# Prompt attention of a hybrid decoder trunk: one query tile's heads taken in pairs for the turning and the value products

## What was changed

The unit of the turning and the value products becomes a pair w of units: the same query tile with two neighbouring j. A piece is now one 128-key block of one branch for both units and both groups (four turnings, always filling the bank), and a value product takes 256 columns in place of 128. The order of the tiles is new, and differs between the first and the second half. Score memory is placed by branch with a search for free room, freed at the last piece that reads it, and extends into the place of the normed input (xnT) for units 4 to 25, once its store has ended. The early gather of the sample's chunks into xnT moves from unit 16 to unit 28. Cut to its core:

```diff
 AT_RING, AT_LEAD, AT_GROUP, AT_SLOTS = 6912, 4, 4, 5
-AT_ORDER = (0, 4, 7, 1, 6, 2, 5, 3)
+AT_ORDER = ((0, 4, 7, 1, 6, 2, 5, 3), (7, 0, 6, 4, 5, 1, 3, 2))
 AT_SHORT_FIRST = (4, 5, 6)
+AT_SPARE, AT_INPUT = AT_RING + 2 * NP, AT_RING + 2 * NP + KC * TT
+AT_FIRST_INPUT, AT_LAST_INPUT = 4, 26
 
...
-        self.pieces, self.last_piece, self.first_of = [], [], []
-        for n in range(self.N):
-            blocks = [(n, br, t) for br in (1, 2, 0) for t in range(self.tiles(n, br))]
+        self.pieces, self.last_piece, self.first_of, self.last_of = [], [], [], {}
+        for w in range(self.N // 2):
             self.first_of.append(len(self.pieces))
-            for a in range(0, len(blocks), 2):
-                self.pieces.append(blocks[a:a + 2])
+            for br in (1, 2, 0):
+                self.pieces += [(w, br, t) for t in range(self.tiles(2 * w, br))]
+                self.last_of[w, br] = len(self.pieces) - 1
             self.last_piece.append(len(self.pieces) - 1)
...
-        while ready < self.N or queue or waiting:
+        while ready < self.N // 2 or queue or waiting:
...
-        self.place, self.freed, live, at = {}, {}, [], 0
-        size = AT_RING + 2 * NP
+        where = {e: p for p, e in enumerate(self.events)}
+        self.place, self.freed, taken, self.last_input = {}, {}, [], 0
         for n in range(self.N):
             for br in self.by_need(n):
+                first = where["S", self.first_step(n, br)]
+                last = self.last_of[n // 2, br]
                 for g in range(2):
                     w = self.width(n, br)
-                    if at < AT_RING < at + w:
-                        at = AT_RING
-                    if at + w > size:
-                        at = 0
-                    over = [m for m, a, b in live if a < at + w and at < b]
+                    held = [q for q in taken if where["T", q[2]] >= first]
+                    at = min(self.room(n, w, held), key=lambda a: (self.newest(a, w, taken), a))
+                    over = [q[2] for q in taken if q[0] < at + w and at < q[1]]
                     self.place[n, br, g] = at
                     self.freed[n, br, g] = max(over) if over else None
-                    live = [(m, a, b) for m, a, b in live if not (a < at + w and at < b)] + [(n, at, at + w)]
-                    at += w
-        where = {e: p for p, e in enumerate(self.events)}
-        for (n, br, g), m in self.freed.items():
-            first = min(s for s, parts in enumerate(self.steps) for part in parts if part[0] == n and part[1] == br)
-            assert m is None or where["T", self.last_piece[m]] < where["S", first], (n, br, g, m)
+                    taken = [q for q in taken if not (q[0] < at + w and at < q[1])] + [(at, at + w, last)]
+                    if at >= AT_SPARE:
+                        self.last_input = max(self.last_input, last)
+
+    def room(self, n, w, held):
+        zones = [(0, AT_RING), (AT_RING, AT_SPARE)]
+        if AT_FIRST_INPUT <= n < AT_LAST_INPUT:
+            zones.append((AT_SPARE, AT_INPUT))
+        found = []
+        for lo, hi in zones:
+            for at in [lo] + [q[1] for q in held if lo <= q[0] < hi]:
+                if at + w <= hi and not any(q[0] < at + w and at < q[1] for q in held):
+                    found.append(at)
+        return found
+
+    def newest(self, at, w, taken):
+        return max((q[2] for q in taken if q[0] < at + w and at < q[1]), default=-1)
...
     def turns(self, s, queue, waiting, ready):
-        while ready < self.N and self.last_step[ready] + AT_LEAD <= s:
+        while ready < self.N // 2 and self.last_step[2 * ready + 1] + AT_LEAD <= s:
             queue = queue + list(range(self.first_of[ready], self.last_piece[ready] + 1))
             ready += 1
         now = queue[:AT_GROUP + (len(queue) > 8)]
...
+    @staticmethod
+    def head(n):
+        return 2 * (n // (2 * NT)) + n % 2
+
+    @staticmethod
+    def tile(n):
+        return AT_ORDER[n // (2 * NT)][n // 2 % NT]
 
...
-EARLY_CHUNKS = 16
+EARLY_CHUNKS = 28
...
-        spare = k.kT[:, 0:2, :].rearrange("p a n -> p (a n)")
+        zones = ((0, probs), (AT_RING, k.kT[:, 0:2, :].rearrange("p a n -> p (a n)")),
+                 (AT_SPARE, k.xnT[:].rearrange("p a t -> p (a t)")))
...
             def turn(pc):
-                n = plan.pieces[pc][0][0]
-                pe.wait_ge(scaled, 6 * n + max(2 * (3, 1, 2)[br] for _, br, t in plan.pieces[pc]))
+                w, br, t = plan.pieces[pc]
+                m = NCMP if br == 0 else P
+                pe.wait_ge(scaled, 6 * (2 * w + 1) + 2 * (3, 1, 2)[br])
                 if pc >= 2:
                     pe.wait_ge(pt_v if pc % 2 else pt_a, (pc - 2) // 2 + 1)
-                for b, (n, br, t) in enumerate(plan.pieces[pc]):
-                    m = NCMP if br == 0 else P
-                    for g in range(2):
-                        last = nc.tensor.transpose(k.ps[0:m, 4 + pc % 2, (2 * b + g) * P:(2 * b + g + 1) * P],
-                                                   region(n, br, g, t * P, m), k.ident[:])
+                for g in range(2):
+                    for jj in range(2):
+                        last = nc.tensor.transpose(k.ps[0:m, 4 + pc % 2, (2 * g + jj) * P:(2 * g + jj + 1) * P],
+                                                   region(2 * w + jj, br, g, t * P, m), k.ident[:])
                 last.then_inc(pt_ps, 1)
 
             def values(pc):
-                n = plan.pieces[pc][0][0]
-                if pc == plan.first_of[n] and n >= 2:
-                    pe.wait_ge(gatedo, n - 1)
+                w, br, t = plan.pieces[pc]
+                m = NCMP if br == 0 else P
+                if pc == plan.first_of[w] and w >= 2:
+                    pe.wait_ge(gatedo, w - 1)
                 pe.wait_ge(pt_v if pc % 2 else pt_a, pc // 2 + 1)
-                for b, (n, br, t) in enumerate(plan.pieces[pc]):
-                    m = NCMP if br == 0 else P
-                    for g in range(2):
-                        at = (1 + 2 * br) * P + g * HD
-                        vals = k.vc[:, half(g)] if br == 0 else k.kvtok[:, plan.first_tile(n, br) + t, at:at + HD]
-                        last = nc.tensor.matmul(k.ps[half(g), 6 + n % 2, 0:P], vals,
-                                                pt[0:m, pc % NPT, (2 * b + g) * P:(2 * b + g + 1) * P],
-                                                start=(br == 1 and t == 0), stop=(br == 0))
+                for g in range(2):
+                    at = (1 + 2 * br) * P + g * HD
+                    vals = k.vc[:, half(g)] if br == 0 else k.kvtok[:, plan.first_tile(2 * w, br) + t, at:at + HD]
+                    last = nc.tensor.matmul(k.ps[half(g), 6 + w % 2, 0:2 * P], vals, pt[0:m, pc % NPT, 2 * g * P:2 * (g + 1) * P],
+                                            start=(br == 1 and t == 0), stop=(br == 0))
...
         def copied(pc):
-            m = NCMP if plan.pieces[pc][0][1] == 0 else P
-            w = 2 * P * len(plan.pieces[pc])
-            return pt[0:m, pc % NPT, 0:w], k.ps[0:m, 4 + pc % 2, 0:w]
+            m = NCMP if plan.pieces[pc][1] == 0 else P
+            return pt[0:m, pc % NPT, :], k.ps[0:m, 4 + pc % 2, :]
...
                         elif plan.freed[n, br, g] is not None:
-                            dve.wait_ge(pt_ps, plan.last_piece[plan.freed[n, br, g]] + 1)
+                            dve.wait_ge(pt_ps, plan.freed[n, br, g] + 1)
+                        if first and plan.place[n, br, g] >= AT_SPARE:
+                            dve.wait_ge(xn_out, 16)
...
-            def gate(n):
-                j, i = n // NT, AT_ORDER[n % NT]
-                dve.wait_ge(pvd, plan.last_piece[n] + 1)
-                dst = k.zgn[:, j, i * P:(i + 1) * P]
-                nc.vector.tensor_tensor(dst, k.ps[:, 6 + n % 2, 0:P], dst, ALU.mult).then_inc(gatedo, 1)
+            def gate(w):
+                j, i = plan.head(2 * w), plan.tile(2 * w)
+                dve.wait_ge(pvd, plan.last_piece[w] + 1)
+                dst = k.zgn[:, j:j + 2, i * P:(i + 1) * P]
+                nc.vector.tensor_tensor(dst, k.ps[:, 6 + w % 2, 0:2 * P].rearrange("p (a n) -> p a n", a=2), dst, ALU.mult
...
                 if n == EARLY_CHUNKS:
                     pool.wait_ge(xn_out, 16)
+                    pool.wait_ge(pt_ps, plan.last_input + 1)
                     for m in range(4):
```

More of the change, by code:

```diff
@@ L2117, in __init__ @@
         for n in range(self.N):
-            i = AT_ORDER[n % NT]
+            i = self.tile(n)
             full, rest = [], []
@@ L2183, in turns, with first_step @@
         return queue[len(now):], now, ready
+    def first_step(self, n, br):
+        return min(s for s, parts in enumerate(self.steps) for q in parts if q[:2] == (n, br))
     def by_need(self, n):
-        return sorted((1, 2, 0), key=lambda br: min(s for s, parts in enumerate(self.steps) for q in parts if q[:2] == (n, br)))
+        return sorted((1, 2, 0), key=lambda br: self.first_step(n, br))
```

(25 more changed lines are left out.)

## The computation

```python
def nsa_core(q, gates, q_pos, kc, vc, ks_blk, vs_blk, kw, vw, kw_pos):
    ...
    s_c = jnp.einsum('btgjd,bcgd->btgjc', qg, kc).astype(f32) - slopes[None, None, :, :, None] * c_dist[None, :, None, None, :]
    p_c = masked_softmax(s_c, c_mask[None, :, None, None, :])
    o_c = jnp.einsum('btgjc,bcgd->btgjd', p_c, vc)
    ...
    p_s = masked_softmax(s_s.reshape(b, tq, N_KV, hg, nk * SEL_BLOCK), (s_dist >= 0).reshape(b, tq, N_KV, 1, nk * SEL_BLOCK))
    o_s = jnp.einsum('btgjm,btgmd->btgjd', p_s, v_g.reshape(b, tq, N_KV, nk * SEL_BLOCK, HEAD_DIM))
    ...
    p_w = masked_softmax(s_w, w_mask[None, :, None, None, :])
    o_w = jnp.einsum('btgjl,blgd->btgjd', p_w, vw)
    g = gates.reshape(b, tq, N_BRANCH, N_KV, hg)[..., None]
    o = g[:, :, 0] * o_c + g[:, :, 1] * o_s + g[:, :, 2] * o_w
    return o.reshape(b, tq, D_N).astype(q.dtype)
```

## Baseline

| what | us |
| --- | --- |
| time, median of three runs (1677.68 to 1682.85) | 1679.1 |
| the profiled execution's own time | 1680.46 |
| its span | 1678.7 |
| PE busy in the span | 1624.0 |
| DVE (VectorE) busy | 854.6 |
| ACT (ScalarE) busy | 576.9 |
| POOL (GpSimd) busy | 396.6 |
| first score product of the attention | at 668.39 |
| last value product of the attention | at 911.3 |

### Profiler output for the unedited kernel

How to read it: one execution, slowest core, us unless ns; L and a number is a source line. 1 busy time by engine, 2 the same in 40 slices (tenths; PEclk the granted TensorE clock), 3 DMA queues, 4 the chain that set the end, 5 groups by cost and what they waited for, 6 DMA issues and landing times. The chain is left out here.

```text
span 1678.7 us, 45635 instructions
## 1 busy us (share of the span) xinstructions
PE 1624.0 (97%) x20051; PEld 1163.1 (69%) x20051; DVE 854.6 (51%) x1790; ACT 576.9 (34%) x1244; POOL 396.6 (24%) x455
## 2 busy tenths in 40 slices
PE   8999999999999999999999999999999999999997
PEld 6788777777777555676767889766578888445443
DVE  3433456556555354776776664541152465624344
ACT  5221344454533213666663111223312211102444
POOL 0212223333331130556444220223100032000120
PEclk9999999999999999999999999999999999999999
DMA  5112000100101314712001976468611420700001
GB/s 168 38 50 57 3 17 17 29 17 16 29 17 35 89 32 101 231 74 86 18 2 62 309 286 208 144 144 193 156 26 25 142 60 1 277 0 1 26 25 50
DMA packets 111450, 136.81 MB, mean 82 GB/s; under 512 B 42940, under 2 KB 93829, under 8 KB 106046
## 3 DMA queue, kind: packets, MB, share of 16 engines
q1 hardware_dynamic: 102002, 84.61, 17.3%
q0 software_dynamic: 9216, 49.29, 9.4%
q10 hardware_dynamic: 36, 0.01, 0.0%
HBM read 121.28 MB, written 17.15 MB: 82 GB/s over the span
## 5 line engine op out<-in xcount | busy, mean ns | idle before, releaser
L1265 PE MATMUL ps<-xnT,rw_side_w 64*64 64x344 f32 x2304 | 219.3, 459 | 1.6 <-issue 0.9
L1265 PEld LDWEIGHTS ps<-xnT,rw_side_w 64*64 64x64 f32 x2304 | 98.1, 135 | 33.6 <-issue 12.9
L2733 PE MATMUL ps<-xnT,zT 128*128 128x344 f32 x384 | 120.1, 457 | 0.0
L2447 POOL TENSOR_SCALAR probs<-probs,row_sums,gates 128x63 f32<-128x63 f32 (+6 forms) x148 | 95.6, 662 | 94.8 <-DVE row_sums L2403 94.3
L2733 PEld LDWEIGHTS ps<-xnT,zT 128*128 128x128 f32 x384 | 69.5, 190 | 33.1 <-issue 3.4
L2352 ACT ACTIVATE probs<-probs,neg_max 128x63 f32<-128x63 f32 (+6 forms) x148 | 87.5, 595 | 0.0
L2325 PE MATMUL ps<-probsT,kvtok 128*64 128x128 f32 x1056 | 75.3, 280 | 0.0
L2298 PE MATMUL ps<-kT,zT 64*128 64x512 f32 (+3 forms) x384 | 72.0, 485 | 2.5 <-DVE neg_max L2393 1.6
L2368 ACT ACTIVATE probsT<-ps 128x512 f32<-128x512 f32 (+1 forms) x80 | 45.9, 574 | 82.3 <-PE ps L2311 82.3
L3443 POOL TENSOR_TENSOR mT<-mT,gate_n 128x258 f32<-128x258 f32 x28 | 23.7, 854 | 211.7 <-DVE gate_n L3406 211.7
L2311 PE MATMUL ps<-ident,probs 128*128 128x128 f32 (+1 forms) x460 | 68.1, 279 | 4.8 <-DVE probsT L2424 3.2
(11 more groups left out here) (625 smaller groups left out, 3584.5 us busy)
## 6 DMA issues: line engine op xcount, KB each, us to landing
w_z<-in_w_in_dram SPq DMA_DIRECT2D x13, 512.0 KB, 5.0
xnT_kept<-xnT SPq DMA_DIRECT2D x1, 4128.0 KB
x_tok<-in_x_prompt_dram SPq DMA_DIRECT2D x8, 512.0 KB
rw_side_w<-in_w_in_dram SPq DMA_DIRECT2D x16, 256.0 KB, 3.3
zT<-in_w_in_dram SPq DMA_DIRECT2D x8, 512.0 KB
ring_k<-in_w_in_dram SPq DMA_DIRECT2D x8, 512.0 KB, 5.3
w_out<-in_w_out_dram SPq DMA_DIRECT2D x1, 4096.0 KB
h_tok<-in_x_prompt_dram SPq DMA_DIRECT2D x8, 512.0 KB, 8.3
```

The source lines that it names most:

```text
L1265: last = nc.tensor.matmul(k.ps[half(f), bank, 0:CG], w.side[half(e), g // 3 % 2, c, half(f)], k.xnT[half(e), c, third(g)], start=(phase == ...
L2447: nc.gpsimd.tensor_scalar(every, every, ls[:, at:at + 1], k.gates[:, i, gate:gate + 1], ALU.mult, ALU.mult).then_inc(scaled, 1)
L2733: ins = self.nc.tensor.matmul(self.k.ps[:, self.banks[n % nb], 0:CG], self.w[:, t % 2, c, :], self.k.xnT[:, c, g * CG:(g + 1) * CG], start ...
```

## On the chip

The edit cost 0.90% of the run time.

The changed kernel takes 1697.6 us (median of five runs, 1694.9 to 1706.1), where the kernel before took 1682.9 us in the runs beside it: a ratio of 1.0090 (95% interval 1.0057 to 1.0122). It is slower by 0.9%, about 15 us. The profiled execution of after is the slowest of the five; in it the granted clock averages 0.66 from 1080 to 1120 us, in a stage that the change doesn't touch.

A forecast was written before the change was run, and what follows sets the result against it. PE was taken to bound the attention, with about 10 us idle. Wider products 5, full pieces 4 and GpSimd waits 4, minus 5 for rounds without new pieces, gave 8 us less: 1671 us, range 1662 to 1680.

The forecast's parts named there:

- the one that gave GpSimd longer to scale: In the attention, one branch for two units before the next gives GpSimd longer; 4 of 11.7 us turning waits come back.
- Rounds in which the queue has no new pieces: In the attention, eleven of 44 rounds lack new pieces; four or five lose about 1.2 us to masking, 5 us back.
- The wider products: Attention's value products, half as many at twice the columns: each of 74 groups saves 0.06 us, about 5 us.
- Full pieces: In the attention, always full pieces replace half-full last ones in 24 of 32 units, saving roughly 0.2 us each, about 4 us.
- The way to a slower kernel that the prediction named: In attention, eleven rounds each lose 1.2 us, third-tile masking stands some 8 us: about 1687 us; slower by over 0.3%: 0.12.

## Afterwards

### Why the prediction was wrong

Forecast were 8 us less, 1671 us; measured were 1697.6 us against 1682.9 us, about 15 us more. In the attention's trace the change brings 14.6 us of new waits of PE and 7.2 us of lost clock, and, by the difference, spares 4.6 us of work.

The main cause is the pairing: with the pairing alone undone, and the new order, memory and gather kept, the kernel came to 1.0018 of the time before (0.9998 to 1.0038), from 1.0090 (1.0057 to 1.0122). A pair does two things. Its pieces are queued later and in larger bunches, and each of its turnings waits until the second of its two units is scaled. PE's waits for GpSimd went from 2.9 to 11.0 us, single ones up to 2.3 us. With most of that scaling left out and all else kept, the paired kernel took 1686.8 us, 1.0009 of the kernel before (0.9978 to 1.0040). By its trace, though, the attention still took 10.4 us more than before, out of 17.2: by the traces the scaling carries two fifths of the loss, by the times nearly all, and its exact share stays open.

- The step that failed, in its sign, is the one that gave GpSimd longer to scale and took 4 us back for it: PE waited 8.1 us more for GpSimd. Two things were wrong in it. Going through one branch for both units may give the later branches more time, which no run shows, but the first branch of a pair is asked for as soon as the pair is queued, and for both units. At 811.66 us the turning had stood 2.34 us for a 1024-wide scaling of the second unit that ended at 811.6 us. And the 11.7 us from which 4 were to come back are waits of the weight loads, which run ahead of PE; PE itself waited only 2.9 us for GpSimd before, so 4 could not come back.
- Rounds in which the queue has no new pieces were to cost 5 us, through waits for VectorE's masking. The size is near, the wait is mostly another, so that is luck in part. Queueing narrow pieces as late as the pairs do, without pairing them, added 4.5 us of waits to the kernel without pairs, but only 1.5 of them for masking and 2.8 for the copies of turned pieces; the ratio went from 1.0018 to 1.0033, with intervals that overlap. In the changed kernel itself the waits for masking grew by 2.3 us and those for copies by 4.2. One long wait for a copy, followed through with pieces queued two steps later still, stood for a copy that VectorE had issued behind masks and row coefficients. Nor do empty rounds alone set the cost: with the pieces spread so that only 3 rounds are empty the ratio was still 1.0068.
- The wider products were to save 5 us. Sixteen records of 128 columns and eight of 256 both take 1.02 us, 64 and 127 ns a record, so this term is nothing. The score products of 256 columns (0.96 us) were the wrong row to read it from: the profile marks them 64*128 on the array and the value products 128*64. The Trainium skill, "TensorE: Matmul & The Clock Gate", section "Back-to-back issue gap", gives a sustained spacing of matmuls that grows less than in proportion to the columns. The trace doesn't agree for these two widths: 64 and 127 ns a record are in proportion.
- Full pieces were to save 4 us. The work spared is 4.6 us in all by the difference, and as the width gives nothing, this term fits, though no run measures it alone.
- The clock was left out of the sum. It was 1.00 in the attention before; after, four of the waits are followed by stretches at the 1.2 GHz level, 7.2 us lost. The same page of the Trainium skill, "TensorE: Matmul & The Clock Gate", section "HAM oscillation — how this bites in real kernels", describes a kernel in which DMA waits of some 3 to 5 us between batches of products make the next batch start at the low clock. The trace shows the same after a shorter wait for another engine: turnings every 0.21 us instead of 0.11 right after the 2.34 us wait. It doesn't show it after every such wait. Nor is the low clock the pairing's alone: in the one profiled execution of the kernel without pairs, its slowest, 3.6 us were lost, while its median clock over ten executions is that of the kernel before.
- The way to a slower kernel that the prediction named had two parts. Masking held up by the store of the normed input does not appear: no masking waits for it in the trace after, and new order, memory and gather together cost 0.2% with the pairing undone. That every one of the eleven empty rounds loses 1.2 us, 13 us in all, does not appear either: the waits for masking grew by 2.3 us.

What stays open: queueing each pair's pieces two steps later (a lead of six steps) also took GpSimd's waits down, to 2.6 us, and yet the kernel stayed at 1.0093 (1.0050 to 1.0136), as waits for copies rose from 9.3 to 16.2 us and the clock stayed at 0.991. With the scaling left out the copies rose only to 12.1. Why the longer lead meets waits for copies so much more often was not tested. So it is shown that the pairs cost the time and that cheaper scaling wins much of it back, but not that waits for GpSimd alone are the reason. Nor was the clock's part separated from that of the waits by a run of its own.

### What to carry to other kernels

Before joining two producers' outputs into one consumer's piece, look at when the later producer is ready: the joined piece gets the later one's time, and on an engine that was 96% busy in its stage a few waits of 2 us undo what fuller pieces save. A price for a wider instruction has to come from a row that uses the array in the same way. And where work of two engines covers each other's latency by alternating, a plan should be checked for rounds in which one of the two is missing.

### What the runs showed of the hardware

The granted clock of TensorE fell inside a stage in which PE was busy 91% of the time (235.8 of 260.5 us). It fell after waits of PE of 2.34 us (the one at 811.66), 2.04 us (before 841.81), 1.48 us (before 687.18) and 1.29 us (before 881.47), the last two with one of 0.44 us behind them. It did not fall after each such wait: the clock stayed at 1.00 after waits of 1.65 us (before 743.06) and 1.78 us (before 916.68). With most of the scaling left out it fell after a wait of 1.10 us (before 808.07) and stayed after one of 1.79 us (before 909.71), so the length of the last wait alone does not decide. In the kernel before, whose longest wait in the attention was 1.25 us, it stayed at 1.00.
